# Matmuls on constants at the heads of the two layers of a hybrid decoder trunk

**Profile.** How to read it: one execution, slowest core, us unless ns; L and a number is a source line. 1 busy time by engine, 2 the same in 40 slices (tenths; PEclk the granted TensorE clock), 3 DMA queues, 4 the chain that set the end, 5 groups by cost and what they waited for, 6 DMA issues and landing times.

```text
span 776.5 us, 9662 instructions
## 1 busy us (share of the span) xinstructions
PE 716.5 (92%) x3465; PEld 371.6 (48%) x3465; DVE 312.1 (40%) x801; ACT 171.0 (22%) x411; POOL 68.2 (9%) x88
## 2 busy tenths in 40 slices
PE   3999998899999999969699999969999999999985
PEld 2477554544444454433345845454444544444442
DVE  3067652534442332312423676263435323332223
ACT  2013432202211321211301244031113212211121
POOL 1046111000000000000003540300000000000000
PEclk9999999989999999989989999998999999999999
DMA  9970573158999999998993029414699999999941
GB/s 387 420 298 1 223 311 133 55 217 337 403 411 429 422 424 426 428 422 360 422 414 143 1 78 416 167 62 155 273 399 388 426 424 429 422 428 426 419 198 57
DMA packets 21398, 237.85 MB, mean 306 GB/s; under 512 B 2400, under 2 KB 2784, under 8 KB 3424
## 3 DMA queue, kind: packets, MB, share of 16 engines
q1 hardware_dynamic: 21344, 237.14, 73.9%
HBM read 236.08 MB, written 1.05 MB: 305 GB/s over the span
## 4 chain that ended last, share of the span: by engine, by line
PE 87%; DVE 4%; DMA 4%; issue 2%; ACT 1%; SPq 1%; DVEq 0%; POOL 0%; ACTq 0%; POOLq 0%
PE bank L668 25%; PE bank L696 12%; PE bank L641 8%; PE bank L463 8%; PE bank L556 7%; PE bank L708 6%; PE bank L471 5%; PE bank L485 4%; DMA ring<-experts 2%; DMA ring<-w_in 2%; PE bank L680 1%; PE bank L657 1%; PE bank L741 1%; PE bank L802 1%; PE bank L541 1%
## 5 line engine op out<-in xcount | busy, mean ns | idle before, releaser
L668 PE MATMUL bank<-ring,tokens 128*64 128x512 f32 (+2 forms) x672 | 187.6, 603 | 0.0
L1223 DVE TENSOR_SCALAR slot_home<-bank 128x256 fp32r<-128x256 f32 x28 | 11.9, 424 | 210.5 <-PE bank L682 210.5
L696 PE MATMUL bank<-ring,act_turned 128*64 128x512 f32 (+2 forms) x336 | 94.7, 597 | 1.4 <-ACT act_turned L1484 1.4
L668 PEld LDWEIGHTS bank<-ring,tokens 128*64 128x64 f32 (+2 forms) x672 | 58.8, 135 | 76.3 <-issue 76.1
L668 PE MATMUL bank<-slot,tokens 128*64 128x512 f32 (+1 forms) x192 | 85.3, 595 | 0.0
L641 PE MATMUL bank<-selection,token_parts 128*128 128x256 f32 x448 | 72.7, 312 | 4.9 <-DVE selection L1126 3.0
L1484 ACT COPY act_turned<-bank 128x256 f32<-128x256 f32 x28 | 10.4, 372 | 289.5 <-PE bank L682 289.5
L641 PEld LDWEIGHTS bank<-selection,token_parts 128*128 128x128 f32 x448 | 62.3, 208 | 24.7 <-issue 22.3
L668 PE MATMUL bank<-gate_up_slot,tokens 128*32 128x512 f32 (+1 forms) x160 | 70.6, 594 | 0.0
L463 PE MATMUL bank<-ring,hT 128*128 128x512 f32 x128 | 58.6, 620 | 4.8 <-DMA ring<-w_in 3.8
L556 PE MATMUL bank<-area,hT 128*128 128x512 f32 x128 | 59.2, 605 | 0.2
(11 more groups left out here) (282 smaller groups left out, 893.8 us busy)
## 6 DMA issues: line engine op xcount, KB each, us to landing
ring<-experts SPq DMA_DIRECT2D x43, 2048.0 KB, 16.1
ring<-experts SPq DMA_DIRECT2D x43, 1024.0 KB, 19.9
slot<-experts SPq DMA_DIRECT2D x12, 2048.0 KB, 14.3
gate_up_slot<-experts SPq DMA_DIRECT2D x10, 2048.0 KB, 16.6
ring<-w_in SPq DMA_DIRECT2D x6, 3072.0 KB, 14.0
slot<-experts SPq DMA_DIRECT2D x12, 1024.0 KB, 16.1
hT<-experts SPq DMA_DIRECT2D x10, 1024.0 KB, 14.6
area<-w_out SPq DMA_DIRECT2D x2, 4096.0 KB, 21.0
```

The lines of the kernel that those rows point to most:

```text
L668: mm = pe.matmul(bank[0][i * p.w:i * p.w + p.w, :], xT[:, p.par, k, c:c + p.w], up_w[slot_of(j)][:, k * 2 * FF:(k + 1) * 2 * FF], start=False,
L696: mm = pe.matmul(bank[1 + h][c:c + p.w, :], ag[:, k, c:c + p.w], down_w[slot_of(j)][:, k * D + h * 512:k * D + h * 512 + 512], start=(k == ...
L1223: dve.tensor_scalar(home[:, :], bank[2][:, 0:SEQ], 0.0, None, ALU.is_gt).then_inc(home_ok.sem, 1)
```

**Starting point.**

| what | us |
|---|---|
| time, median of 3 runs | 782.05 (781.37 to 782.95) |
| the profiled execution's own time | 778.28 |
| its span in the trace | 776.5 |
| PE busy | 716.5 (92% of the span) |
| share of the chain that ended last: PE | 87% |
| w_in, first layer: three pieces of 3072 KB issued | 2.86 to 4.26 |
| w_in, first layer: median time from issue to landing | 20.1 |
| tokens of the second layer scaled by VectorE, start of the two tiles (0.75 each) | 385.70 and 387.17 |
| end of the last matmul before the second layer | 382.03 |

**Task.**

```python
for l in range(DEPTH):
    h = _rms_norm(x, norm1_g[l])
    proj = h @ w_in[l]                       # (256, 1024) @ (1024, 2304)
    y_pool = _pool_mixer(proj[..., :c0], pool_w[l], pool_scale[l])
    y_lru = _rglru_mixer(proj[..., c0:c1], proj[..., c1:c2], ...)
    y_attn = _attention_mixer(proj[..., c2:c3], proj[..., c3:c4], proj[..., c4:], ...)
    mix = jnp.concatenate([_rms_norm(y_pool, ...), _rms_norm(y_lru, ...), _rms_norm(y_attn, ...)], axis=-1)
    x = x + mix @ w_out[l]
    x = x + _moe(_rms_norm(x, norm2_g[l]), ...)
```

**Change tried.**

`keep_warm` is called ahead of the first transposition of each layer, with 16 matmuls in the first layer and 28 in the second, and in the first layer once more after it, with 20. These go into bank 0 and bank 7.

```diff
+                keep_warm(0, 28 if l else 16)
                 transpose_tokens(0)
+                if not l:
+                    keep_warm(7, 20)
 
 
                 pe.wait_ge(*hT_act.at(l, 4))
```

**Estimate beforehand.** TensorE and its waits were taken to bound the kernel: w_in in the first head, normalised tokens, then hT copies in the second. Gains of 0.7 + 0.8 + 0.7 = 2.2 us gave 779.8 us, between 777.9 and 782.2.

**Outcome.** The edit hardly moved the run time (+0.33%).

The kernel with the change takes 783.30 us (782.04 to 787.56, 20 runs); the kernel before, run beside it, 781.56 us (777.12 to 783.48, 20 runs). The ratio is 1.0033, with a 95% interval of 1.0019 to 1.0048: some 2.6 us slower (the medians themselves are 1.7 us apart). The profiled executions took 782.52 and 778.28 us, with spans of 780.6 and 776.5 us. That pair is further apart (4.1 us) than the ratio says: the execution profiled before is one of the quick ones of a spread of 6.4 us. The traces tell where the time went, and the ratios what it is on average.

A forecast was written before the change was run, and what follows sets the result against it.

The forecast's parts named there:

- The change touches no data; it adds 64 matmuls: In both layers' heads: the change only adds 64 TensorE matmuls of 256 columns and touches no data.
- fill idle time: Heads: 36 first-layer and 28 second-layer fillers, 0.109 us each at full clock, fit TensorE's waits of 3.76 and 4.47 us.
- First layer, 1.0 us if the full clock holds: First projection: full clock held to 16.30 gains 1.0 of 1.4 us, limited by w_in's second piece; chance two in three.
- Second layer, 0.7 us from faster transposes and copies: Second head: faster transposes, then copies of hT taking 1.66 us, let the projection start some 0.7 us earlier.
- Second layer, 1.55 us of clock, a chance of a half: Second projection: starting at full clock instead of 3.1 us at 1.2 GHz gains 1.55 us, chance a half.
- Little of it is given back.: After the heads: little of the 2.2 us gain is lost, since after 85 us all loads are released by PE.
- the 2.2 us that were predicted: Whole kernel: expected gain from both heads, 0.7 + 0.8 + 0.7 = 2.2 us.
- The rival, slow fillers in the second layer, 783.7 us: Second head: 28 fillers at 1.2 GHz take 6.1 us, delay transposes 1.6 us, first layer gains nothing; slower overall: 0.07.

**Why the prediction was wrong.**

The prediction was 779.8 us, between 777.9 and 782.2; the kernel takes 783.3 us and is 0.33% slower than before. The main cause of the outcome is a second wait for instructions to be fetched, behind a jump (the branch at which TensorE goes on with the last groups of experts of the first layer) some 330 us behind the first added matmul: TensorE stands idle for 4.94 us between the first matmul behind the jump and the next, the eight float32 matmuls that follow take 9.81 us in place of 8.30 since the clock is at 1.2 GHz for longer, and the group ends 6.1 us later against the moment at which the jump is reached. With all added matmuls cut to one column the kernel still took 788.1 us, 1.0% more than before; with eight more such matmuls, 16 instructions, ahead of the jump it took 780.1 us, as before. With the change and four fillers fewer in the first layer the second wait stood eight instructions further on in the code and was 1.59 us long, and the kernel took 781.2 us, as before.

- **"The change touches no data; it adds 64 matmuls", "fill idle time".** This is the step that failed. The cost of the added matmuls was counted as their run time alone, which was indeed hidden (though the first sixteen took 0.22 us each, twice the 0.109 that was reckoned). That they lengthen the code ahead of a jump was not counted. The profile had the sign: TensorE's longest wait for nothing that the profile shows (6.9 us at one place) stood at that jump in the kernel before, while the same branch in the second layer, where nothing is jumped over, cost 0.66 us. Of the two queues whose packets are instructions, the larger, q8, has 33 packets of 0.54 MB in all, 16 KB each, and the wait at the jump is 6.5 to 7.1 us in every kernel measured. The Trainium skill, in "Runtime: NRT & Kernel Launch", section "Instruction fetch mechanics", says that instructions are fetched in blocks of 16 KiB, 256 instructions, and that a taken branch to a block that isn't there waits for its fetch. The trace agrees, in the size of the packets and in the wait. That the block behind the target's can be waited for too is what the runs here showed.
- **First layer, 1.0 us if the full clock holds.** Right in size: 0.92 us, and what was left over went, as said, to the landing of w_in (the chain waits for the second piece, until 23.66). But half of it was given back in the attention of the first layer: 0.40 us are left where the jump is reached.
- **Second layer, 0.7 us from faster transposes and copies.** Right: from the last combination of the experts to the start of the projection it took 9.64 us in place of 10.34, by the chains of both kernels (386.55 to 396.19, 380.86 to 391.20).
- **Second layer, 1.55 us of clock, a chance of a half.** The full clock held through the gaps: the projection took 27.70 us in place of 29.43, 1.73 us less. The 1.55 was a reading a little off: a granted clock of 0.66 from 394 to 395 us puts the return of the full clock at 394.7 and not 394.3, which makes 3.5 us at 1.2 GHz, worth 1.74.
- **"Little of it is given back."** A second miss, for a reason that I had not thought of. The loads did follow TensorE. But the clock did not: with the second layer's fillers alone the kernel led by 1.98 us behind the projection, then stood at 1.2 GHz for 6.8 us in place of 3.4 in the attention and again at the router, and had lost the lead by 552 us; it took 780.2 us, 0.12% less than before, with an interval that holds no difference. So even without the second wait the 2.2 us that were predicted are not there: with the code pushed past the edge by 16 idle instructions the ratio was 0.9994 (0.9978 to 1.0010). In the change itself the 2.4 us gained at the second head were kept.
- **The rival, slow fillers in the second layer, 783.7 us.** It did not come: 28 took 3.23 us, at the full clock. That its time is close to the measured 783.3 us is chance.

The lesson is about what a small edit can touch. The range was built from the terms at the heads and none of them was far off; the time came out wrong through a term with no place in the list, the wait for code behind the jump.

What stays open: single executions of the kernel before differ by up to 6.4 us (777.1 to 783.5), which no trace here explains; and why the same thin stretch of the attention costs 3.4 us of low clock in the kernel before, 6.8 us when it comes two or three microseconds earlier, and 3.4 us again when it comes 3.6 us earlier (with four fillers fewer) was seen in one trace each, not taken apart.

**What to carry to other kernels.**

Instructions that run in idle time can still have a cost where the program jumps later: here they moved the edges of the fetched blocks. After any edit ahead of a jump, read the "issue" waits at its target, and where a second one stands behind the first few instructions, shift the code by a few idle instructions (here sixteen brought the time of the kernel with one-column fillers from 788.1 to 780.1 us) or cut the edit by a few (here four matmuls, 783.3 to 781.2 us). A gain of a microsecond or two on TensorE has to be followed through the next stretches in which it is thin: compare the granted clock there before you count it.

**What the runs showed of the hardware.**

- Behind the jump two packets of instructions come, in every kernel measured, 5.8 to 6.4 us apart, here with the DMA engines full; what differs is whether TensorE has work until the second. In the kernel after, one starts between 338 and 340 us and one between 344 and 346 us; each is followed by TensorE's next matmul (342.79 and 348.31). In the kernel before they start between 340 and 342 and between 346 and 348 us, TensorE's next matmul follows the first (343.55), and no matmul waits for the second. With four fillers fewer the second packet starts between 342 and 344 us, while TensorE still works, and the wait ends at 345.83. The DMA views (queue, kind: packets, MB, share) of the kernel before, one line of each, of 340 to 342 and 346 to 348 us:

```profile
q8 instruction: 1, 0.02, 3.2%
q8 instruction: 1, 0.02, 3.4%
```

and of the kernel after, of 338 to 340 and 344 to 346 us:

```profile
q8 instruction: 1, 0.02, 3.2%
...
q1 hardware_dynamic: 59, 0.84, 98.2%
q8 instruction: 1, 0.02, 3.4%
```

- Sixteen instructions that do next to nothing moved the kernel with one-column fillers from 788.1 to 780.1 us. 6.5 us of that lie, in the traces, between the jump and the end of the eight matmuls behind it.
- The clock in the first microseconds of a trace is not what the row says. The windows of the kernel before have the granted clock at 1.00 up to 13 us and at 0.97 from 13 to 16, yet its first sixteen transposes took 3.62 us, like those of the second layer at 0.50 (3.67 us), and the first sixteen fillers of the kernel after took 3.59 us, 0.22 each, while later 28 took 3.23 us, 0.115 each. The durations tell the level; the row does not, up to the first change that it records.
- Gaps do not always bring the clock down: 1.4 us idle, eight transposes, 0.4 us idle, eight transposes and 1.4 us idle, behind the second layer's 28 fillers, left the granted clock at 1.00, in the change and with the second layer's fillers alone.
